# Sixteen weight slabs multiplied in fp32 as loaded, and retention keys with one tile per head, in a backbone step on eight cores

### Which function is being tuned?

```python
def trunk_layer(x, mod, s0_ret, s0_hg, use_rope, lp):
    ...
    x = x + 0.5 * g1 * swiglu(modulate(rms_norm(x, nw[0]), sh1, sc1), lp['ffn1_w13'], lp['ffn1_w2'])
    mix, s_ret, s_hg = mixer(modulate(rms_norm(x, nw[1]), sh2, sc2), s0_ret, s0_hg, use_rope, lp)
    x = x + g2 * mix
    x = x + 0.5 * g3 * swiglu(modulate(rms_norm(x, nw[2]), sh3, sc3), lp['ffn2_w13'], lp['ffn2_w2'])
```

### What does the change do?

The slabs `hq` and `gh` (`DIRECT`), sixteen in all, are no longer split. Their matmul takes the raw slab as it was loaded and the own tokens' input in fp32, `h_own`, a new tile: two matmuls of 512 columns in place of six (`direct_slab`). A raw slot of such a slab is free when TensorE has multiplied it, not when it is split (`raw_used`). There are 7 raw slots and 5 split slots; the ring from `hp` on has 15. The lead is no longer a constant: `ahead(n)` is the last split slab within the next 6 whose split slot can be free, which among split slabs is n + 4. GpSimd splits only the first feed-forward.

In the second norm ACT writes `h_own` (`own_h_act`), one 1024-wide copy rounds it into `h_hi`, one 1024-wide subtraction makes `h_lo`. The two late half updates stand behind the fourth and the eighth own part. The second half's norm follows query slab 0 on PE, not slab 1; `xown` moves behind slab 6, and ACT's copy of it to the end. The splits of `hf0` 0 to 2 stand in the loop over the other tokens. In the second HGRN2 preparation the key sum shares the tile `att`.

In the retention each head's rotated key and query lie in one tile of 128 rows (`k_rot`, `q_head`): one score matmul and one state matmul where there were two. DVE writes the rotated key in two instructions of 64 partitions, the decayed queries in two products for eight, the decayed keys in two for eight; the zeroing of `q_pad` goes. The cached state is laid out to match on the host.

```diff
-RAW, SLOTS, LEAD = 5, 6, 5
+DIRECT = ('hq', 'gh')
+RAW, SLOTS = 7, 5
+SPLIT = [_key[0] not in DIRECT for _key in ORDER]
+RANK = [sum(SPLIT[:_n]) for _n in range(len(ORDER) + 1)]
+SPLITS = [_n for _n in range(len(ORDER)) if SPLIT[_n]]
+def ahead(n):
+    last = min(n + RAW, len(ORDER)) - 1
+    return max((m for m in SPLITS if m <= last and RANK[m] < RANK[min(n, len(ORDER))] + SLOTS), default=-1)
...
+        def raw_used(eng, n):
+            if SPLIT[n]:
+                wait_split(eng, n)
+            else:
+                eng.wait_ge(slab_done, n + 1)
...
         def load_slab(sp, n):
             if RAW_LAST[n] is not None:
-                wait_split(sp, RAW_LAST[n])
+                raw_used(sp, RAW_LAST[n])
...
         def slab_ready(eng, n):
-            eng.wait_ge(raw_loaded[RAW_SLOT[n]], 16 * (RAW_TURN[n] + 1))
-            if n >= SLOTS:
-                eng.wait_ge(slab_done, n - SLOTS + 1)
+            raw_ready(eng, n)
+            if RANK[n] >= SLOTS:
+                eng.wait_ge(slab_done, SPLITS[RANK[n] - SLOTS] + 1)
...
+        def direct_slab(pe, key_, src, turned=(), tiles=None):
+            name, i = key_
+            n, group = N[key_], (name, i // 4)
+            raw_ready(pe, n)
+            if turned and i in (0, 2):
+                mix_read(pe, turned[i // 2])
+            if i % 4 == 0:
+                acc_begin(pe, group)
+            for kk in range(2):
+                k = 2 * (i % 4) + kk
+                if tiles:
+                    pe.wait_ge(tiles, k + 1)
+                done = pe.matmul(acc_of(group), src[:, k, :], raw_of(n, slice(kk * BW, (kk + 1) * BW)), start=(k == 0), stop=(k == KT - 1))
+            done.then_inc(slab_done, 1)
...
         def second_norm_dve(dve):
...
             rstd_dve(dve, 1)
             dve.wait_ge(mod_done, mod_count(SH2))
+            for k in range(KT):
+                scaled_dve(dve, 0, k)
+                if k % 4 == 3:
+                    last_half_dve(dve, KT - 2 + k // 4, 1)
+                    square_add_half_dve(dve, HALVED + k // 4, 1)
+            own_lo_dve(dve)
+            rstd_dve(dve, 2)
+            scaled_dve(dve, 1, 0)
+            scaled_dve(dve, 1, 1)
             for k in range(KT):
                 if k + 2 < KT:
+                    scaled_dve(dve, 1, k + 2)
+                rest_lo_dve(dve, k)
+                if k >= KT - 3:
+                    split_dve(dve, N["hf0", k - KT + 3])
...
         def second_norm_act(act):
...
             for k in range(KT):
+                own_h_act(act, k)
+                if k % 4 == 3:
+                    square_half_act(act, KT - 2 + k // 4, 1)
+            own_hi_act(act)
+            rstd_act(act, 2)
+            for k in range(KT):
+                rest_hi_act(act, k)
+                if k >= KT - 3:
+                    split_act(act, N["hf0", k - KT + 3])
             mix_ready(act, "xown")
...
         def hg_prep_act(act, f, n):
...
             act.preload_act_table_set(LOG_EXP_TABLE)
-            split_act(act, n + LEAD + 1)
+            split_act(act, ahead(n + 1))
             hg_level_act(act, f, 0)
...
         def ret_turn_k(dve, pair):
...
-                dve.tensor_tensor(k_rot[:, a, :], turn[:, 0, :], turn[:, 1, :], op).then_inc(ret_k, 1)
+                for e in range(2):
+                    dve.tensor_tensor(k_rot[halves(part), 2 * pair + e, :], turn[halves(e), 0, :], turn[halves(e), 1, :], op).then_inc(ret_k, 1)
...
-                    for part in range(2):
-                        done = pe.matmul(bank[:, e * BW + c * P:e * BW + (c + 1) * P], k_rot[:, 2 * n + part, c * P:(c + 1) * P],
-                                         q_pad[:, h, part, :], start=(part == 0), stop=(part == 1))
+                    done = pe.matmul(bank[:, e * BW + c * P:e * BW + (c + 1) * P], k_rot[:, h, c * P:(c + 1) * P],
+                                     q_head[:, h, :], start=True, stop=True)
...
-                    for part in range(2):
-                        done = pe.matmul(bank[:, cols], rq_dec[:, w, h, part, :], s_ret[:, w, h // 2, part, :],
-                                         start=False, stop=(w == 1 and part == 1))
+                    done = pe.matmul(bank[:, cols], rq_dec[:, w, h, :], s_ret[:, w, h, :], start=False, stop=(w == 1))
...
                 else:
-                    own_slab(pe, key_, h_hi, h_lo, (), (hlo_done, KT) if name == "hq" and i < 4 else None)
+                    direct_slab(pe, key_, h_own, (), own_done if name == "hq" and i < 4 else None)
                 hg_step_pe(pe, key_)
-                if key_ == ("hq", 1):
+                if key_ == ("hq", 0):
                     norm_second_pe(pe, 1)
                 if key_ == ("hq", 3):
                     rows_turn_pe(pe)
+                if key_ == ("hq", 6):
+                    turn_pe(pe, "xown", [x[:, k, 0:P] for k in range(KT)])
```

More of the change, by code:

```diff
@@ L366, in split_dve @@
             for n in range(lo_issued[0], min(upto + 1, len(ORDER))):
+                lo_issued[0] = n + 1
+                if not SPLIT[n]:
+                    continue
                 if POOL_COLS[n]:
@@ L442, in wide_slab @@
                 for m, (w, r) in enumerate(((w_hi, src_hi), (w_hi, src_lo), (w_lo, src_hi))):
-                    done = pe.matmul(acc_of(key_)[:, 0:2 * P] if near else acc_of(key_), w[:, n % SLOTS, at * P:(at + 1) * P],
+                    done = pe.matmul(acc_of(key_)[:, 0:2 * P] if near else acc_of(key_), w[:, RANK[n] % SLOTS, at * P:(at + 1) * P],
                                      r[:, k, :].rearrange("p (c t) -> p c t", t=P)[:, 0:NT:NT - 1, :] if near else r[:, k, :],
@@ L474, in own_slab @@
                 for m, (s, w) in enumerate(((src_hi, w_hi), (src_hi, w_lo), (src_lo, w_hi))):
-                    done = pe.matmul(acc_of(group), s[:, k, 0:P], w[:, n % SLOTS, cols],
+                    done = pe.matmul(acc_of(group), s[:, k, 0:P], w[:, RANK[n] % SLOTS, cols],
                                      start=(k == 0 and m == 0), stop=(k == KT - 1 and m == 2))
@@ L490, in value_slab @@
                     for m, (s, w) in enumerate(((h_hi, w_hi), (h_hi, w_lo), (h_lo, w_hi))):
-                        done = pe.matmul(acc_of(group), s[:, k, c * P:(c + 1) * P], w[:, n % SLOTS, cols],
+                        done = pe.matmul(acc_of(group), s[:, k, c * P:(c + 1) * P], w[:, RANK[n] % SLOTS, cols],
                                          start=(k == 0 and m == 0), stop=(k == KT - 1 and m == 2))
@@ L1173, in ret_tables_act @@
             act.dma_start(row_pos[:].rearrange("p w t -> p (w t)"), d["row_pos"].to_broadcast([P, 2 * P])).then_inc(ret_in, 16)
-            act.dma_start(s_ret[:].rearrange("p w a b n -> p (w a b n)"), d["s_ret"]).then_inc(s_ret_in, 16)
+            act.dma_start(s_ret[:].rearrange("p w h n -> p (w h n)"), d["s_ret"]).then_inc(s_ret_in, 16)
         def ret_turn_k(dve, pair):
             first, second = 2 * pair, 2 * pair + 1
-            for n, (a, b, op) in enumerate(((first, second, ALU.subtract), (second, first, ALU.add))):
-                m = 2 * pair + n
+            for part, (a, b, op) in enumerate(((first, second, ALU.subtract), (second, first, ALU.add))):
+                m = 2 * pair + part
                 acc_read(dve, ("rk", a))
@@ L1428, in down2_pe @@
                 for m, (s, w) in enumerate(((u2_hi, w_hi), (u2_hi, w_lo), (u2_lo, w_hi))):
-                    done = pe.matmul(mix[1][:, b, :], s[:, j % 3, k % 2, :], w[:, n % SLOTS, cols],
+                    done = pe.matmul(mix[1][:, b, :], s[:, j % 3, k % 2, :], w[:, RANK[n] % SLOTS, cols],
                                      start=(k == 0 and m == 0), stop=(k == FT - 1 and m == 2))
@@ L1495, in _ @@
         def _(pool):
-            for n in range(N["hq", SLOTS]):
+            for n in range(N["hq", 0]):
                 split_pool(pool, n)
@@ L1651, in _ @@
             for i in range(8):
-                split_act(act, N["hp", i] + LEAD)
+                split_act(act, ahead(N["hp", i]))
                 if i == 0:
@@ L1661, in _ @@
             for i in range(8):
-                split_act(act, N["rp", i] + LEAD)
+                split_act(act, ahead(N["rp", i]))
                 if i == 5:
@@ L1666, in _ @@
             for i in range(8):
-                split_act(act, N["wo", i] + LEAD)
+                split_act(act, ahead(N["wo", i]))
             token_norm_act(act, 0)
@@ L1673, in _ @@
             for n in steps(("up2", 0), ("down2", FT - 1)):
-                split_act(act, n + LEAD)
+                split_act(act, ahead(n))
                 name, i = ORDER[n]
@@ L1750, in _ @@
                     ret_begin(dve)
-                    dve.memset(q_pad[:], 0.0).then_inc(ret_set, 1)
                 if key_ == ("rv", 0):
@@ L1766, in _ @@
             for i in range(8):
-                split_dve(dve, N["hp", i] + LEAD)
+                split_dve(dve, ahead(N["hp", i]))
                 if i % 4 == 3:
@@ L1777, in _ @@
             for i in range(8):
```

(6 more changed lines are left out.)

180 lines of the change are left out of this document (75 added, 105 removed).

### What does the profiler show before the change?

How to read it: one execution, slowest core, us unless ns; L and a number is a source line. 1 busy time by engine, 2 the same in 40 slices (tenths; PEclk the granted TensorE clock), 3 DMA queues, 4 the chain that set the end, 5 groups by cost and what they waited for, 6 DMA issues and landing times.

```text
span 906.4 us, 10597 instructions; the slowest of 8 cores (901.6 to 906.4 us)
## 1 busy us (share of the span) xinstructions
PE 847.2 (93%) x4009; PEld 703.6 (78%) x4009; DVE 622.0 (69%) x911; ACT 342.1 (38%) x470; POOL 82.7 (9%) x78
## 2 busy tenths in 40 slices
PE   4999999999999999998798999997999998889995
PEld 1888888888888888886687889876888886668884
DVE  3749757655655665368599556688649828979995
ACT  3231111001110001114555445556656347568882
POOL 0203222111111121120000000000000000000000
PEclk9599999999999999999899999998999999989999
DMA  8969855555555553332652424546346299989990
GB/s 239 265 190 319 289 187 187 180 191 186 186 191 205 198 183 142 107 112 69 211 186 80 138 98 159 209 125 200 116 142 205 89 271 345 282 285 324 335 315 23
DMA packets 49635, 176.04 MB, mean 194 GB/s; under 512 B 6288, under 2 KB 6576, under 8 KB 49456
## 3 DMA queue, kind: packets, MB, share of 16 engines
q1 hardware_dynamic: 48144, 170.77, 57.3%
q10 hardware_dynamic: 1440, 4.59, 1.4%
HBM read 172.70 MB, written 2.64 MB: 193 GB/s over the span
## 4 chain that ended last, share of the span: by engine, by line
PE 80%; DVE 11%; ACT 4%; issue 2%; DMA 2%; SPq 0%; POOL 0%; DVEq 0%; ACTq 0%; POOLq 0%
PE acc L443 44%; PE acc L475 8%; PE acc L491 8%; DVE w_lo L371 4%; PE mix L1429 3%; PE acc L427 3%; PE mix L475 3%; PE mix L565 1%; DMA c_col<-c_col_dram 1%; ACT w_hi L359 1%; PE mix L1012 1%; PE mix L1028 1%; PE acc L456 1%; DMA raw<-w_dram 1%; PE mix L499 1%
## 5 line engine op out<-in xcount | busy, mean ns | idle before, releaser
L371 DVE TENSOR_TENSOR w_lo<-raw,w_hi 128x1024 fp32r<-128x1024 f32 x183 | 223.1, 1234 | 86.8 <-ACT w_hi L359 54.3
L443 PE MATMUL acc<-h_hi,w_hi 128*128 128x512 f32 (+1 forms) x480 | 181.6, 378 | 6.5 <-DVE w_lo L371 6.4
L443 PE MATMUL acc<-h_lo,w_hi 128*128 128x512 f32 (+1 forms) x480 | 180.8, 377 | 0.0
L443 PE MATMUL acc<-h_hi,w_lo 128*128 128x512 f32 (+1 forms) x480 | 180.8, 377 | 0.0
L359 ACT ACTIVATE w_hi<-raw 128x1024 fp32r<-128x1024 f32 x109 | 113.5, 1055 | 38.2 <-DMA raw<-w_dram 18.9
L349 POOL TENSOR_SCALAR w_hi<-raw 128x1024 fp32r<-128x1024 f32 x74 | 82.5, 1114 | 330.0 <-PE acc L443 244.9
L443 PEld LDWEIGHTS acc<-h_hi,w_hi 128*128 128x128 f32 x480 | 91.3, 190 | 23.7 <-DVE w_lo L371 7.4
L443 PEld LDWEIGHTS acc<-h_hi,w_lo 128*128 128x128 f32 x480 | 91.2, 190 | 16.4
L443 PEld LDWEIGHTS acc<-h_lo,w_hi 128*128 128x128 f32 x480 | 91.3, 190 | 16.1
L535 DVE CUSTOM_DVE_ANT_0 dump<-ada_raw,c_row 128x1024 f32<-128x1024 f32 x64 | 93.0, 1453 | 1.0 <-DMA ada_raw<-ada_dram 1.0
L371 DVE TENSOR_TENSOR w_lo<-raw_late,w_hi 128x1024 fp32r<-128x1024 f32 x55 | 66.4, 1224 | 10.7 <-ACT w_hi L359 10.4
(11 more groups left out here) (310 smaller groups left out, 1349.6 us busy)
## 6 DMA issues: line engine op xcount, KB each, us to landing
raw<-w_dram SPq DMA_DIRECT2D x183, 512.0 KB, 5.5
ada_raw<-ada_dram SPq DMA_DIRECT2D x72, 512.0 KB, 5.0
raw_late<-w_dram SPq DMA_DIRECT2D x55, 512.0 KB, 10.4
x<-x_dram SPq DMA_DIRECT2D x4, 512.0 KB, 8.9
mod_rows<-mod_rows_dram SPq DMA_DIRECT2D x4, 512.0 KB, 7.2
hg_sin<-s_hg_dram SPq DMA_DIRECT2D x2, 512.0 KB, 6.2
out_hg_dram<-hg_attout ACTq DMA_DIRECT2D x2, 512.0 KB, 3.0
ret_sin<-s_ret_dram ACTq DMA_DIRECT2D x1, 1024.0 KB, 13.5
```

Of the source, the lines that this page charges most:

```text
L371: dve.tensor_tensor(w_lo[:, n % SLOTS, :], raw_of(n), w_hi[:, n % SLOTS, :].bitcast(F32), ALU.subtract).then_inc(lo_split, 1)
L443: done = pe.matmul(acc_of(key_)[:, 0:2 * P] if near else acc_of(key_), w[:, n % SLOTS, at * P:(at + 1) * P], r[:, k, :].rearrange("p (c t) ...
```

### How fast was the old version?

| | us |
|---|---|
| median of 3 runs (908.05 to 961.62) | 908.56 |
| the profiled execution, its own time | 908.22 |
| its span on the slowest core (core 4) | 906.4 |
| spans of the eight cores | 901.6 to 906.4 |
| busy PE, DVE, ACT, POOL in the span | 847.2, 622.0, 342.1, 82.7 |

### Did it help?

New time over old: 0.9864, so faster.

The changed kernel takes 896.96 us in the median of six runs (894.25 to 898.70), beside 908.65 of the kernel before in the same rounds: ratio 0.9864, 95% interval 0.9832 to 0.9897. The forecast was 898.0, range 891 to 906. The profiled execution took 894.83 us, and its slowest core is core 3 (span 893.0), where before it was core 4 (906.4).

What follows compares the result with a forecast made beforehand. TensorE holds 80% of the chain, so savings count only where it waits or in its own work where it doesn't. From 908.22 us, -6.05 + 1.6 - 6.05 = -10.5 gives 897.7, median 898.0; range 891 to 906.

Steps and rivals of the forecast that it cites:

- Price of a direct slab: Own-token slabs: two fp32 matmuls of 512 columns take 1.73 us, 0.35 us more than the six of a split slab.
- Rival (e): Direct slabs: a direct matmul is as fast as a rounded one, 2.5 us gained, total 895 us; chance 0.01.
- First place: Second norm with query slabs, 406 to 451 us: earlier norm, then a wait for hf0.3's load; -6.05 us, bounds -7.85 and -4.
- (f): Second norm: loads behind side are held by more than h_lo, gain only 2 to 4 us, total 902 to 906; chance 0.07.
- Second place: Second gate's slabs, 598 to 633 us: rk1's load delays the exponentials, gh6 and gh7 cost more; +1.6 us, bounds +0.2 and +3.
- (d): Norm and gate slabs: the splits themselves are the bound, total 883 us, shown by an earlier gate chain; chance 0.08.
- Third place: Retention, 709 to 758 us: score steps and state product halve, the latter's gain not whole; -6.05 us, bounds -7 and -5.
- VectorE's half-tile instructions "beside full matmuls": Retention: four more half-tile instructions at 0.6 us, fewer products; hidden beside full matmuls, 1 us if uncovered.
- The rest "costed at nothing": Five split slots, a lead of four and two more raw slots: no cost, as wide TensorE stretches cover rounding and split.
- rival (b): Second feed-forward: the shorter lead makes TensorE wait at most 1.4 us in each of 11 blocks, total 913; chance 0.06.
- rival (c): Query slabs: short waits drop the clock to 1.2 GHz, matmuls take 1.73 us each, total 906 us; chance 0.08.

Runs made afterwards that it cites:

- the two runs of the changed kernel: The full change against the kernel before, measured first and once more beside the follow-up kernels: ratios 0.9864 and 0.9814.
- the row late: Norm-weight row's load issued ahead of rq0 instead of gh5: in the changed kernel ratio 0.9798, in the kernel before 1.0009, both to the kernel before.

### Why was the prediction right, and where it was not?

The sum of -10.5 us stands against 10.2 to 10.8 by landmarks and 11.7 in the medians. By steps:

- **Price of a direct slab: right.** The changed kernel's chain has

```profile
412.14 5.15 PE acc L497 x12
```

  which is twelve records, six matmuls, 0.86 us each; 1.72 a slab against 1.73. Rival (e) is out. The page "FP8 and Floating Point Precision" of the Trainium skill, section "TensorE Precision Notes", says that a true fp32 matmul makes four passes through the array; the trace agrees, with 0.86 us beside 0.23 for a rounded one.
- **First place: right, in mechanism and size, on the core that counts.** Relative to the earlier start of 2.63 us, the norm's matmuls moved 6.5 us (6.6 forecast), hf0.0 10.4 (10.0), hf0.3 8.0 (7.85); the wait was 3.79 (4.1). The low clock cost 2.5 instead of 1.8: the table by stretch behind the wait shows 0.68 for 8.1 us, where 24 matmuls take 5.46 at the full clock. So the place brought 5.57 of the 6.05, which also rules out (f). What I did not see is that other cores gain more: core 1's first stage is 47.5, since its hf0.3 landed in 7.1 us instead of 9.9, its wait was 1.03 and its granted clock stayed at 1.00. The time is that of the latest core.
- **Second place: failed.** Forecast +1.6 (bounds +0.2 to +3), measured -0.24 on core 3; in the mean of cores 4 to 7 the two runs of the changed kernel are 0.8 below and 1.0 above the kernel before (159.1). The exponentials do wait for rk1's load, as forecast. It landed 0.7 sooner (603.46 + 8.20 = 611.66, not 612.4), and the scores behind the chain came 0.1 later, not 0.9. Behind the wait TensorE spent 3.8 us at the lower level of the clock instead of 6.0 (0.52 granted from 618.9 to 622.9 and full behind it, beside 0.57 from 627.0 to 634.0), which gives back half of the 2.2 us and covered the 0.7 that gh6 and gh7 cost. But the step that was wrong is the reading of the kernel before: gh5's load did not set the chain there, VectorE with its splits did. With the row late in both, the changed kernel's stage is 2.4 us shorter (159.0 to 156.7), and without that move rk1's load took this back on the late cores. Where the load came early (five of the eight cores) the wait was 2.4 to 3.3 us instead of 4.9, the sign that the prediction had set for (d): the splits did bound this chain, but the 25 us of (d) were never there, as other waits are next.
- **Third place: the first part right, one term mis-sized.** Scores halved to 1.78 each, the output product by 3.46. VectorE's half-tile instructions "beside full matmuls", 1 us uncovered, were uncovered: the wait of 1.28 at 695.32, 1.5 us in all (the lead over the kernel before fell from 8.4 at the second half's attention to 6.9 at the first scores). From the scores on the stage gained 5.99, the forecast being 6.05.
- **The rest "costed at nothing": right as a sum, wrong as a statement.** The lead of four did no harm in the second feed-forward: 83.5 us from its first to its last transposes in both kernels, and the table by stretch answers to the earlier trace rows with 82.98 busy of 84 in its second line (the first is the stretch ahead of the level scores, 7.40 busy of 13):

```profile
605.90:618.90 13.00, 7.40 (x34) 5.39 (x32) 10.99 (x18) 8.02 (x15) 0.00 (x0) 0.89 0.45 162
797.00:881.00 84.00, 82.98 (x368) 66.46 (x366) 75.36 (x78) 65.70 (x77) 0.00 (x0) 1.00 0.82 277
```

  so rival (b) is out, and rival (c) as well, since the queries ran at 0.86 a matmul. But the seven raw slots are worth 5 to 7 us in the second place. That a slot count also sets where a split is issued I had not worked out.

The end was right partly by luck: the second place came out 1.8 us better than its forecast, the third 1.6 and the first 0.5 worse, and so three errors left 0.3. That the profiled pair differs by 13.4 and not by 10.8 is chance as well, the 2.63 us of an earlier start.

### What carries over to other kernels?

Where a change takes work off one engine, look in the queue of loads for what was hidden behind that work: here three loads of 256 to 512 KB and one row, harmless before, took back up to 6 and nearly 4 us in their stages, and moving them gave most of it again. A lead counted in slabs changes its meaning when some slabs no longer use the slots; work out for each late slab where its split is issued, with the old and the new rule. And on several cores compare a stage over all of them: the spread shows which wait is a load, and the latest core is what is paid for.

### What did the runs show of the hardware?

The same load behind the same queue took 7.1 us on core 1, 9.9 on core 3 and 10.6 on core 6 in one execution. On two chips cores 0 and 1 ran at a lower clock through the second feed-forward, busy all the time; this is the table by stretch of the changed kernel there, core 1 and then core 3 (clock after the five busy columns):

```profile
815.00:880.00 65.00, 65.00 (x256) 53.92 (x255) 53.88 (x55) 46.54 (x54) 0.00 (x0) 0.82 0.90 303
...
795.00:860.00 65.00, 65.00 (x288) 52.20 (x287) 59.95 (x62) 52.45 (x61) 0.00 (x0) 1.00 0.94 313
```

There TensorE did 256 matmuls where the other did 288, without a wait. From 815 to 845 us the granted clock is 0.81 on cores 0 and 1 and 1.00 on cores 2 and 3 of the same die, all four busy all the time; 0.81 is neither full speed nor the half of it that follows the waits above. Why these two cores, the runs do not say.
